# Moving four cached-value products of the samples in between the first attention units

## The chip, the cores and the metric

The kernel runs on one core of a Trainium2 chip, in one launch. The metric is the device time of that core in microseconds (us). A profiled execution has a span, from its first to its last instruction, and its own time a little above it.

## The reference

One step of a one-layer decoder: a prompt of 1024 tokens and eight samples of one token each, every sample with a paged cache of 1024 past keys and values. Half of the mixing heads are gated linear attention (GLA), the other half "diff" attention with two softmax maps per head; then an output projection, a hierarchical mixture of experts and a final norm.

```
w = probs(q1, k1) - lam * probs(q2, k2)              # diff_attend, 4 heads
o = einsum('bqhk,bkhv->bqhv', w, v)
...
# prompt: causal, blocks of 128 queries
# samples: keys = cache pages + the new key, vals = cache pages + the new value
past_v = cache_v[l, page_table].reshape(dec_b, past_len, DIFF_HEADS, DIFF_V_DIM)
xs, ks_, vs_, ss = hybrid_layer(xs, p, lam, lam_init, state_gla[l], past_k, past_v)
```

The change concerns the last line's product of the samples' weights with `past_v`.

## The kernel before

**Products of the cached values.** Eight samples with eight pages each make 64 pages of 256 KB. They are used four at a time, in sixteen products (`value_quad(k)`, k = 0 to 15, L2598 to L2609): product k takes page k % 8 of the samples 0 to 3 (k below 8) or 4 to 7. It is four float32 matmuls of 128x8 weights (the exponentials `dsc`) by 128x512 values; each shows twice in the trace, so one product is eight rows of L2607. Products 0 to 7 add up in PSUM bank 6, 8 to 15 in bank 7.

**Where the pages lie and who loads them.** Three buffers `vq` are used in turn: the first in `mix_reg`, the other two in `kv[:, 0]` and `kv[:, 1]` (`VBUF`, L496). SyncE (SP) loads the pages in one loop in order (L757 to L771): for each product it waits until the product that last used the buffer is done (`s_vq` against `VBEFORE[k] + 1`), reads four page numbers, and issues four DMAs. From product 4 on, the buffer of product k was last used by product k - 3. Behind the loop, on the same queue, stand the nine stores of the new values (L778), the loads of the output weights' last two parts (L753, called by `load_wo`), and, once GpSimd (POOL) has put the samples' attention together (L960 to L964), two loads of the prompt's rows (L802).

**The order on TensorE (PE).** The program's PE part is one list in program order, and a wait in it holds everything behind it. Products 0 to 2 stand in the projection of the keys; then `project(DVG, after=between_values)` computes the values in nine steps: eight of 24 matmuls of 128x512, and for the samples' rows a short step (L2437). After each step come a transposition of keys (L2481, L2482) and the products named in `QUADS_AT`:

```
QUADS_AT = [(3,), (4,), (5, 6), (7,), (8, 9), (10,), (11, 12), (13,), (14, 15)]
```

Then the attention of the prompt runs over units u = 0 to 31 (block i = u // 4 of 128 queries, head u % 4), with ten more rounds to drain. In round u, PE computes the two score maps of unit u (L2739, and the mask L2742), transposes the combined weights of unit u - 2 (`fill`, L2687), and multiplies those of unit u - 3 by the values (L2755) into bank 6 or 7, by the block's parity. VectorE (DVE) takes the maxima of unit u (L1902), and combines the two maps of unit u - 1 (L1978 to L1982); ScalarE (ACT) takes the exponentials (L1329) and copies the transposed weights (L1307). From u = 11 on, each round also carries a piece of the output projection (`early_product`, 12 or 24 matmuls of 128x512, bank 5).

**What becomes of the products.** In round 0 DVE waits for all sixteen and masks both banks by head into `vmask` (L1990, two instructions). In rounds 1 and 3 PE multiplies them by two selectors (L2764, two float32 matmuls each, four rows), into bank 7; in rounds 2 and 4 DVE copies the 8x512 results out (L1996: `out1`, `out2`). `out2` releases POOL's five instructions and, on PE, the values of block 1 in bank 7 (round 7). In rounds 6 and 9, ACT and one round later DVE convert the output weights' last parts (`split_wo`, L1247 and L1842).

Of the kernel before, what the change touches and what calls it, by code (L numbers as in the profile page):

```python
# [15 lines left out]
ALU = mybir.AluOpType  # L16
# [3 lines left out]
P = 128  # L20
# [3 lines left out]
NB = 8  # L24
T = SEQ + NB
NT = SEQ // P
H = 4
DK, DV = 64, 128
# [3 lines left out]
NPG = PAST // PAGE  # L32
# [44 lines left out]
def proj_units():  # L77

    units = []
    for g, (kind, _, w) in enumerate(GROUPS):  # L80
# [4 lines left out]
        else:  # L85
# [5 lines left out]
UNIT_AT = {u: i for i, u in enumerate(UNITS)}  # L91
UNITS_TO = [sum(1 for u in UNITS if u[0] <= g) for g in range(len(GROUPS))]

DEC = {n: i + 1 for i, n in enumerate(("max", "exp_in", "sums", "new_in", "weights", "masked", "out1", "out2",
                                       "normed"))}
EARLY = 6
DEC_AT = 21
# [3 lines left out]
VQ = 2 * NPG  # L101
# [61 lines left out]
def build(nc, I, O):  # L163
    ctx = ExitStack()
    with ctx:
# [3 lines left out]
        def sem(name):  # L169
            return ctx.enter_context(nc.semaphore(name))  # L170

        ps = ctx.enter_context(nc.psum_tensor("ps", [P, 8, 512], F32))
# [65 lines left out]
        gt = sb("gt", [P, 2, 512])  # L238
# [7 lines left out]
        kv = sb("kv", [P, 2, 2048])  # L246
# [20 lines left out]
        dtmp = dsm[:, 68:132].rearrange("p (m b) -> p m b", m=8)  # L267
        vq = [v.rearrange("p (j c) -> p j c", j=4) for v in
              (mix_reg[:, 6 * T:6 * T + 2048], kv[:, 0], kv[:, 1])]
        vmask = kv[:, 0, 0:1024].rearrange("p (s c) -> p s c", s=2)  # L270
        vout = kv[0:NB, 1].rearrange("p (s c) -> p s c", s=4)
        dmx = sb("dmx", [P, NB * 8])
        dmb = sb("dmb", [P, NB * 8])
# [4 lines left out]
        lsel = sb("lsel", [P, 2, 12])  # L278
        lhead = sb("lhead", [P, H])
# [149 lines left out]
        s_dec = sem("decode_vector_steps")  # L429
# [3 lines left out]
        s_vq = sem("value_products")  # L433
        s_vs = sem("values_by_sample")
# [1100 lines left out]
        def _(dve):  # L1535
# [105 lines left out]
            for u in range(4, 12):  # L1641
# [3 lines left out]
                if u == 6:  # L1645
                    dve.wait_ge(s_par, 16 * N_PAR)
                    dve.tensor_scalar(glag[:], glag[:], SC, None, ALU.mult).then_inc(s_glag, 1)
                    for i in range(2):
                        ins = dve.tensor_tensor_reduce(kv[:, 1, DK * i:DK * i + DK], lams[:, 2 * i], lams[:, 2 * i + 1],
                                                       1.0, 0.0, ALU.mult, ALU.add, lamw[:, i:i + 1])  # L1650
# [66 lines left out]
            for p in range(2):  # L1717
# [27 lines left out]
                for c in range(NT + 1):  # L1745
                    if c < NT:
                        n = p * NT + c
# [10 lines left out]
                    if c >= 1:  # L1758
                        n = p * NT + c - 1
# [3 lines left out]
                        for h in range(2):  # L1763
                            hp = slice(64 * h, 64 * h + 64)
                            ins = dve.scalar_tensor_tensor(
                                sbd[hp, p, h, :], sbd[hp, p, h, :], es[hp, P * c - 1:P * c],
                                ps[hp, 3, P * h:P * h + P], ALU.mult, ALU.add)
# [168 lines left out]
            for u in range(UN + 11):  # L1936
# [28 lines left out]
                if u % H == 2 and 0 <= (u - 18) // H < EARLY:  # L1965
                    t = (u - 18) // H
# [6 lines left out]
                if 1 <= u <= UN:  # L1973
                    v = u - 1
# [9 lines left out]
                if u - 1 in WO_AT:  # L1984
                    split_wo(2 + WO_AT.index(u - 1))

                if u == 0:
                    dve.wait_ge(s_vq, VQ)
                    for s in range(2):
                        ins = dve.tensor_tensor(vmask[:, s].rearrange("p (h v) -> p h v", h=H),  # L1990
                                                ps[:, 6 + s, :].rearrange("p (h v) -> p h v", h=H),
                                                lhead[:].unsqueeze(2).to_broadcast([P, H, DV]), ALU.mult)
                    ins.then_inc(s_dec, 1)
                if u in (2, 4):
                    dve.wait_ge(s_vs, u // 2)
                    dve.tensor_copy(vout[:, u // 2 - 1], ps[0:NB, 7, :]).then_inc(s_dec, 1)  # L1996
                if u == 12:
                    dve.wait_ge(s_g1, 32)
                    link(dve.tensor_scalar(gbc[:], gbc[:], SC, None, ALU.mult))
# [366 lines left out]
        def _(pe):  # L2366
# [231 lines left out]
            def value_quad(k):  # L2598
                half, g = k // NPG, k % NPG
                if k == 0:  # L2600
                    pe.wait_ge(s_deca, 1)
                    pe.wait_ge(s_osr, 1)
                if g == 0:
                    pe.matmul(ps[:, 6 + half, :], zer16[:], hTh[:, 0, 0:512], start=True, stop=False)
                pe.wait_ge(s_vp[VBUF[k]], 64 * VNTH[k])
                for j in range(4):
                    ins = pe.matmul(ps[32 * j:32 * j + 8, 6 + half, :], dsc[:, 4 * half + j, g, :], vq[VBUF[k]][:, j],  # L2607
                                    start=False, stop=g == NPG - 1)
                ins.then_inc(s_vq, 1)  # L2609
# [16 lines left out]
            for u in range(UNIT_AT[(DKG, 3, 2)] - 3, UNIT_AT[(DKG, 3, 2)] + 1):  # L2626
                pe.wait_ge(s_ev[BANK[u]], NTH[u])
            pe.wait_ge(s_ml, NT + 1)
            QUADS_AT = [(3,), (4,), (5, 6), (7,), (8, 9), (10,), (11, 12), (13,), (14, 15)]

            def between_values(t, _):
                natural(t + 1, KNAT[t], kdh, kdl)
# [59 lines left out]
            def early_product(t, q):  # L2692

                half, part = q // 2, q % 2
                cs = slice(512 * half, 512 * half + 512)
                pe.wait_ge(s_wol, KC // 2)
                if 2 * t + half and not part:
                    pe.wait_ge(s_x1, 2 * t + half)
                if part:
                    pe.wait_ge(s_ml, MIXED + t + 1)  # L2700
                for k in range(4 * part, 4 * part + 4):
                    ins = split_mm(ps[:, 5, :], mixh[:, k, span(t)], mixl[:, k, span(t)], wo_hl[k // 4][0][:, k % 4, cs],
                                   wo_hl[k // 4][1][:, k % 4, cs], k == 0, k == KC - 1)
                if part:
                    ins.then_inc(s_om, 1)
# [20 lines left out]
            for u in range(UN + 10):  # L2726
                if u < UN:
                    i, h = u // H, u % H
                    n = (i + 1) * P
                    if u >= 2:  # L2730
                        pe.wait_ge(s_p, 2 * (u - 1) if u < 16 else 2 * u)
                    q = slice(P * i, P * i + P)
                    for c in range(0, n, 512):
                        ks = slice(c, min(n, c + 512))
                        own = ks.stop == n
                        for part, (lh, rh) in enumerate(((qdh, kdh), (qdh, kdl), (qdl, kdh))):
                            for m in range(2):
                                hp = slice(DK * m, DK * m + DK)
                                pe.matmul(scores(u, m)[:, ks], lh[hp, h, q], rh[hp, h, ks], start=part == 0,  # L2739
                                          stop=part == 2 and not own)  # L2740
                    for m in range(2):
                        pe.matmul(scores(u, m)[:, P * i:P * i + P], identb[:], maskb[:], start=False,  # L2742
                                  stop=True).then_inc(s_qk, 1)
                if 2 <= u < UN + 2:
                    fill(u - 2, 0)
                if 3 <= u < UN + 3:
                    v = u - 3
                    i, h = v // H, v % H
                    pe.wait_ge(s_wTe, FILL0[v + 1])
                    if h == 0 and i == 1:  # L2750
                        pe.wait_ge(s_dec, DEC["out2"])
                    if h == 0 and i >= 2:
                        pe.wait_ge(s_ml, MIXED + i - 1)
                    for j in range(i + 1):
                        ins = pe.matmul(ps[:, 6 + i % 2, DV * h:DV * h + DV], wT[:, v % 2, j], vd[:, j, DV * h:DV * h + DV],  # L2755
                                        start=j == 0, stop=j == i)
                    ins.then_inc(s_pv, 1)
                if u in (1, 3):
                    m = u // 2
                    pe.wait_ge(s_dec, DEC["masked"])  # L2760
                    if m:
                        pe.wait_ge(s_dec, DEC["out1"])
                    for s in range(2):
                        ins = pe.matmul(ps[0:NB, 7, :], lsel[:, m, 4 - 4 * s:12 - 4 * s], vmask[:, s], start=s == 0,  # L2764
                                        stop=s == 1)
                    ins.then_inc(s_vs, 1)
                if 2 <= u < UN + 2 and fills(u - 2) > 1:
                    fill(u - 2, 1)
                if u % H == 2 and 0 <= (u - 10) // H < NT:
                    attn_transpose((u - 10) // H)  # L2770
                if 0 <= (u - 11) // H < EARLY:
                    early_product((u - 11) // H, (u - 11) % H)
                if u % H == 3 and 0 <= (u - 19) // H < EARLY:
                    early_transpose((u - 19) // H, 0)
                if u == UN + 4:
                    product(EARLY, 0)
                if u == UN + 8:
                    product_part(0)
                if u % H == 0 and 0 <= (u - 20) // H < EARLY:
                    early_transpose((u - 20) // H, 1)  # L2780
                if u == UN + 8:
                    product_part(1)
                if u % H == 1 and 0 <= (u - 21) // H < EARLY:
                    early_router((u - 21) // H)
                if u == UN + 4:
                    product(EARLY, 1)
                if u == UN + 6:
                    pe.wait_ge(s_dec, DEC["normed"])
                    for h in range(H):
                        ins = pe.transpose(ps[:, 6, NB * h:NB * h + NB], dod[:, DV * h:DV * h + DV], ident[0:NB, 0:NB])  # L2790
                    ins.then_inc(s_mT, 1)
                if u == UN + 9:
                    product_sum()
# [217 lines left out]
```

## Time and profile before

| what | us |
|---|---|
| median of 3 runs | 898.94 |
| the runs | 892.56, 901.09, 898.94 |
| the profiled execution: time | 899.62 |
| the profiled execution: span | 897.9 |
| PE busy in the span | 785.7 |
| DVE busy in the span | 563.9 |
| ACT busy in the span | 440.5 |

Times of rows count from the start of the span. PE is busy 88% of it; the attention units start at 397.8. Busy time of PE is that of overlapping matmuls, so the end of one row and the start of the next say more than its duration. "PEclk" is the share of the full TensorE clock that was granted (1.0 is 2.4 GHz, 0.5 is 1.2 GHz). Rows with "SPq" are DMA issues of SyncE: the first issue's start, and the time to the last one's end. What stands in brackets is the idle time before a row and what ended it.

### The profile page before, as it was taken

Reading aid. Unit: us, or ns where it says so; the run is one execution under the profiler, and the core shown is the slowest. Engines: PE = TensorE matmul, PEld = TensorE weight load, DVE = VectorE, ACT = ScalarE, POOL = GpSimd, SP = SyncE. Lnnn points to the kernel's source line nnn. Section 1 sums busy time; section 2 is a strip of 40 time slices with the busy share of each in tenths; the row PEclk is TensorE's granted clock in tenths of the full one; section 3 lists DMA queues with packets and bytes.
Section 4 is the critical chain, followed back from the end, with each engine's and each line's share of the span. In section 5 each row is a group of like instructions: output and inputs, shape, how many; then the busy total and the mean of one; then the engine's idle time right before and its main releaser. Section 6 shows DMA issues by size and latency. Waiting matters only on the chain. (4 is left out here: it accounts for less than half of the span.)

```text
span 897.9 us, 16425 instructions
## 1 busy us (share of the span) xinstructions
PE 785.7 (88%) x6255; PEld 495.7 (55%) x6255; DVE 563.9 (63%) x924; ACT 440.5 (49%) x852; POOL 247.9 (28%) x168
## 2 busy tenths in 40 slices
PE   4999989859899999986899999987199999998884
PEld 3666634335456653423456666634188878776641
DVE  6643559767354452128777877355858777787748
ACT  6432012456763321226567766443236767876723
POOL 3112986730225000002000100000132554434304
PEclk9999989979999999988999999988589999999998
DMA  9415794701013357893111111135569899999764
GB/s 315 104 51 147 250 299 144 241 0 48 0 51 98 83 175 248 258 303 133 47 48 72 71 51 68 49 119 208 170 217 338 298 280 307 303 336 342 219 210 189
DMA packets 98691, 154.70 MB, mean 172 GB/s; under 512 B 13573, under 2 KB 63301, under 8 KB 98610
## 3 DMA queue, kind: packets, MB, share of 16 engines
q1 hardware_dynamic: 91266, 132.97, 44.5%
q0 software_dynamic: 5728, 16.94, 7.5%
q10 hardware_dynamic: 1616, 3.70, 1.1%
q8 instruction: 51, 0.84, 0.4%
q14 instruction: 30, 0.25, 0.1%
HBM read 128.97 MB, written 27.48 MB: 174 GB/s over the span
## 5 line engine op out<-in xcount | busy, mean ns | idle before, releaser
L922 POOL TENSOR_TENSOR kv<-kv,gt 128x1024 f32<-128x1024 f32 x32 | 79.7, 2518 | 51.5 <-DMA kv<-in_cache_k 51.5
L2369 PE MATMUL ps<-hT_reg,w_reg 128*128 128x344 f16 x280 | 86.6, 309 | 0.0
L2371 PE MATMUL ps<-hT_reg,w_reg 128*128 128x344 f16 x280 | 86.5, 309 | 0.0
L2370 PE MATMUL ps<-hT_reg,w_reg 128*128 128x344 f16 x280 | 86.5, 309 | 0.0
L950 POOL TENSOR_TENSOR rst<-rst,neghalf 128x1 f32<-128x1 f32 (+3 forms) x27 | 24.7, 917 | 215.0 <-DVE rst L1883 215.0
L986 POOL DMA_INDIRECT sum_scratch<-kv,dest x23 | 60.6, 2636 | 78.2 <-DMA sum_scratch<-kv,dest 72.4
L2369 PE MATMUL ps<-w_reg,hT_reg 128*128 128x512 f16 x192 | 73.3, 382 | 1.9 <-ACT kv L1164 1.9
L2370 PE MATMUL ps<-w_reg,hT_reg 128*128 128x512 f16 x192 | 73.0, 380 | 0.0
L2371 PE MATMUL ps<-w_reg,hT_reg 128*128 128x512 f16 x192 | 73.0, 380 | 0.0
L1902 DVE TENSOR_REDUCE mxs<-ps 128x1 f32<-128x640 f32 (+7 forms) x48 | 45.7, 952 | 32.7 <-PE ps L2742 32.6
L1329 ACT ACTIVATE hT_reg<-ps,mxn 128x128 f32<-128x128 f32 (+7 forms) x64 | 47.1, 740 | 18.5 <-DVE mxn L1903 17.1
L2369 PE MATMUL ps<-hT_reg,dg_reg 128*128 128x128 f16 (+5 forms) x256 | 53.6, 236 | 2.0 <-DVE hT_reg L2196 2.0
L1627 DVE TENSOR_REDUCE gbc<-kv 128x16 f32<-128x1024 f32 x32 | 38.9, 1214 | 25.5 <-POOL kv L922 25.5
L2369 PE MATMUL ps<-hT_reg,mix_reg 128*128 128x128 f16 (+4 forms) x256 | 53.1, 235 | 1.4 <-DVE mix_reg L2036 0.8
L2370 PE MATMUL ps<-hT_reg,dg_reg 128*128 128x128 f16 (+5 forms) x256 | 53.5, 235 | 0.0
L2370 PE MATMUL ps<-hT_reg,mix_reg 128*128 128x128 f16 (+4 forms) x256 | 53.1, 235 | 0.0
L2371 PE MATMUL ps<-hT_reg,mix_reg 128*128 128x128 f16 (+4 forms) x256 | 53.0, 234 | 0.0
L974 POOL DMA_INDIRECT hT_reg<-h_scratch,tok x25 | 31.6, 1262 | 65.9 <-PE ps L2864 38.6
L2369 PE MATMUL ps<-w_reg,mix_reg 128*128 128x512 f16 x128 | 49.3, 385 | 0.0
L2370 PE MATMUL ps<-w_reg,mix_reg 128*128 128x512 f16 x128 | 49.0, 383 | 0.0
L2371 PE MATMUL ps<-w_reg,mix_reg 128*128 128x512 f16 x128 | 49.0, 383 | 0.0
L1307 ACT ACTIVATE hT_reg<-ps 128x512 f32<-128x512 f32 (+3 forms) x48 | 23.4, 488 | 47.0 <-PE ps L2687 46.0
(437 smaller groups left out, 2071.6 us busy)
## 6 DMA issues: line engine op xcount, KB each, us to landing
kv<-in_cache_k SPq DMA_DIRECT2D x64, 256.0 KB, 3.2
w_reg<-in_w_gate SPq DMA_DIRECT2D x16, 1024.0 KB, 6.9
w_reg<-in_w_up SPq DMA_DIRECT2D x16, 1024.0 KB, 13.4
w_reg<-in_w_down SPq DMA_DIRECT2D x16, 1024.0 KB, 14.3
w_reg<-in_w_in SPq DMA_DIRECT2D x12, 1024.0 KB, 7.1
mix_reg<-in_cache_v SPq DMA_DIRECT2D x32, 256.0 KB, 3.1
kv<-in_cache_v SPq DMA_DIRECT2D x32, 256.0 KB, 3.0
mix_reg<-in_x_prompt SPq DMA_DIRECT2D x8, 512.0 KB, 8.5
```

The source lines that it names most:

```text
L922: pool.tensor_tensor(pg, pg, qbc[:, b % 2].unsqueeze(1).to_broadcast([P, 2, 512]), ALU.mult).then_inc(s_kq, 1)
L950: pool.tensor_tensor(rst[pr, cr], rst[pr, cr], neghalf[pr, cr], ALU.pow).then_inc(s_rs, 1)
L974: pool.indirect_dma_start(out=xg[0:r, e % 2, g, :], out_offset=None, in_=h2d[:, :], in_offset=rows_at, bounds_check=T, oob_is_err=False).t ...
L986: pool.indirect_dma_start(out=sumd[:, :], out_offset=bass.IndirectOffsetOnAxis(ap=dest[0:r, 2 * e + g:2 * e + g + 1], axis=0), in_=yb[0:r, ...
L1307: act.activation(wT[:, v % 2, 4 * f:4 * f + w], ps[:, 4, 0:P * w].rearrange("p (j q) -> p j q", j=w), ACT.Copy).then_inc(s_wTe, 1)
L1329: act.activation(prob[:, u % 3, m, 0:n], scores(u, m), ACT.Exp, scale=DK ** -0.5 * ISC2, bias=mxn[:, u % 2, m:m + 1], accum_out=rsum[:, i ...
L1627: dve.tensor_reduce(dsc[:, b, 2 * s:2 * s + 2], kv4[:, s].rearrange("p (g m d) -> p g m d", g=2, m=8), AX, ALU.add).then_inc(s_kh, 1)
L1902: link(dve.tensor_reduce(mxs[:, u % 2, ms], sc, AX, ALU.max))
L2369: pe.matmul(out, lh, rh, start=start, stop=False)
L2370: pe.matmul(out, lh, rl, start=False, stop=False)
L2371: return pe.matmul(out, ll, rh, start=False, stop=stop)
```

## The change

The products 3 to 11 stand one behind each of the nine steps of the values; 12, 13 with 14, and 15 stand in rounds 0, 1 and 2 of the attention, behind the scores. The mask of bank 6 stays in round 0 and no longer waits for the products of bank 7; the mask of bank 7 moves to round 2. The selectors move from rounds 1 and 3 to 3 and 5 and write bank 5 (free until the first `early_product`), the copies of their results from rounds 2 and 4 to 4 and 6. The mask of bank 6 goes to `gt[:, 0]`, that of bank 7 to the upper half of what it used. The values of block 0 wait for the first mask, those of block 1 for the second, and the first `early_product` waits for `out2`. SyncE's program, the loads' order and the conditions on which they wait are as they were.

```
-DEC = {... "weights", "masked", "out1", "out2", ...}
+DEC = {... "weights", "first_masked", "masked", "out1", "out2", ...}
-        vmask = kv[:, 0, 0:1024].rearrange("p (s c) -> p s c", s=2)
+        vmask = [gt[:, 0], kv[:, 0, 512:1024]]
 # DVE
-                if u == 0:
-                    dve.wait_ge(s_vq, VQ)
-                    for s in range(2):
-                        ins = dve.tensor_tensor(vmask[:, s]..., ps[:, 6 + s, :]..., lhead..., ALU.mult)
-                    ins.then_inc(s_dec, 1)
-                if u in (2, 4):
-                    dve.wait_ge(s_vs, u // 2)
-                    dve.tensor_copy(vout[:, u // 2 - 1], ps[0:NB, 7, :]).then_inc(s_dec, 1)
+                if u in (0, 2):
+                    half = u // 2
+                    dve.wait_ge(s_vq, NPG * (half + 1))
+                    dve.tensor_tensor(vmask[half]..., ps[:, 6 + half, :]..., lhead..., ALU.mult).then_inc(s_dec, 1)
+                if u in (4, 6):
+                    dve.wait_ge(s_vs, u // 2 - 1)
+                    dve.tensor_copy(vout[:, u // 2 - 2], ps[0:NB, 5, :]).then_inc(s_dec, 1)
 # PE
-            QUADS_AT = [(3,), (4,), (5, 6), (7,), (8, 9), (10,), (11, 12), (13,), (14, 15)]
+            QUADS_AT = [(3 + t,) for t in range(NT + 1)]
+            LATE_QUADS = {0: (12,), 1: (13, 14), 2: (15,)}
...
+                if t == 0 and q == 0:                      # early_product
+                    pe.wait_ge(s_dec, DEC["out2"])
...
+                for k in LATE_QUADS.get(u, ()):            # round u, behind the scores
+                    value_quad(k)
...
+                    if h == 0 and i == 0:
+                        pe.wait_ge(s_dec, DEC["first_masked"])
                     if h == 0 and i == 1:
-                        pe.wait_ge(s_dec, DEC["out2"])
+                        pe.wait_ge(s_dec, DEC["masked"])
-                if u in (1, 3):
-                    m = u // 2
+                if u in (3, 5):
+                    m = u // 2 - 1
...
-                        ins = pe.matmul(ps[0:NB, 7, :], lsel[:, m, ...], vmask[:, s], ...)
+                        ins = pe.matmul(ps[0:NB, 5, :], lsel[:, m, ...], vmask[s], ...)
```

## Rows read from the trace of the kernel before

**Rows 1.** Windows: stretch, its length, busy time by engine, PEclk, DMA share, GB/s.
```profile
340.00:397.80 57.80, 55.43 (x364) 22.55 (x357) 10.26 (x20) 11.26 (x16) 0.00 (x0) 1.00 0.83 262
397.80:404.00 6.20, 4.98 (x28) 1.17 (x26) 2.92 (x9) 1.61 (x8) 0.00 (x0) 0.54 1.03 354
404.00:417.00 13.00, 8.67 (x66) 4.11 (x62) 10.03 (x26) 5.88 (x24) 5.08 (x5) 0.89 0.27 110
417.00:440.00 23.00, 17.05 (x103) 10.32 (x102) 17.85 (x37) 14.37 (x43) 1.54 (x2) 0.81 0.35 115
```

**Rows 2.** Timeline of PE, end of the values: start, length, instruction [idle before].
```profile
352.99 1.04 PE L2607 MATMUL ps<-kv,gbc 128*8 128x512 f32 x8
353.85 1.04 PE L2607 MATMUL ps<-mix_reg,gbc 128*8 128x512 f32 x8
...
391.04 1.04 PE L2607 MATMUL ps<-kv,gbc 128*8 128x512 f32 x8
...
393.41 1.04 PE L2607 MATMUL ps<-kv,gbc 128*8 128x512 f32 x8
396.82 1.04 PE L2607 MATMUL ps<-mix_reg,gbc 128*8 128x512 f32 x8 [2.37 <-DMA mix_reg<-in_cache_v]
397.80 0.34 PE L2739 MATMUL ps<-dg_reg 64*128 64x128 f16 x6
```

**Rows 3.** Timeline of SP's DMA issues, the last products' pages and what follows.
```profile
380.21 8.60 SPq L770 DMA_DIRECT2D kv<-in_cache_v  x8
389.57 3.61 SPq L770 DMA_DIRECT2D mix_reg<-in_cache_v  x4
393.22 6.09 SPq L778 DMA_DIRECT2D out_v_prompt<-dg_reg  x8
...
400.14 1.01 SPq L753 DMA_DIRECT2D w_reg<-in_w_out  x2
```

**Rows 4.** DMA issues of 389:393 and 400:401: count, size, us to landing.
```profile
mix_reg<-in_cache_v SPq DMA_DIRECT2D x4, 256.0 KB, 3.4
...
w_reg<-in_w_out SPq DMA_DIRECT2D x2, 1024.0 KB, 6.7
```

**Rows 5.** Timeline of PE, rounds 1 to 6 of the attention.
```profile
400.34 3.58 PE L2764 MATMUL ps<-kv,lsel 128*8 128x512 f32 x4 [1.22 <-DVE kv L1990]
...
404.83 0.48 PE L2739 MATMUL ps<-dg_reg 64*128 64x128 f16 x6
...
406.18 0.33 PE L2687 MATMUL ps<-ident,hT_reg 128*128 128x128 f32 x1 [0.66 <-DVE hT_reg L1982]
...
406.86 1.88 PE L2764 MATMUL ps<-kv,lsel 128*8 128x512 f32 x4
408.67 0.50 PE L2739 MATMUL ps<-dg_reg 64*128 64x256 f16 x6
...
411.64 0.50 PE L2739 MATMUL ps<-dg_reg 64*128 64x256 f16 x6
...
415.13 0.48 PE L2687 MATMUL ps<-ident,hT_reg 128*128 128x128 f32 x2 [2.77 <-DVE hT_reg L1982]
```

**Rows 6.** Timeline of DVE, rounds 4 to 12.
```profile
409.43 0.69 DVE L1902 TENSOR_REDUCE mxs<-ps 128x2 f32<-128x512 f32 x1 [1.40 <-PE ps L2742]
...
411.02 0.67 DVE L1996 COPY kv<-ps 8x512 f32<-8x512 f32 x1
...
412.93 0.89 DVE L1980 SCALAR_TENSOR_TENSOR comb<-rinv,rsum,lamw 128x1 f32<-128x1 f32 x1
...
419.05 0.22 DVE L1980 SCALAR_TENSOR_TENSOR comb<-rinv,rsum,lamw 128x1 f32<-128x1 f32 x1
...
438.81 1.23 DVE L1902 TENSOR_REDUCE mxs<-ps 128x2 f32<-128x1024 f32 x1 [4.03 <-PE ps L2742]
```

**Rows 7.** Timelines of ACT and POOL, rounds 4 to 6.
```profile
417.18 1.91 ACT L1247 ACTIVATE w_reg<-w_reg 128x2048 f16<-128x2048 f32 x1
...
411.77 1.03 POOL L960 TENSOR_TENSOR gs_reg<-dg_reg,dsm 8x512 f32<-8x512 f32 x1 [104.48 <-DVE kv L1996]
```

More of the change, by code:

```diff
@@ L92 @@
 UNITS_TO = [sum(1 for u in UNITS if u[0] <= g) for g in range(len(GROUPS))]
-DEC = {n: i + 1 for i, n in enumerate(("max", "exp_in", "sums", "new_in", "weights", "masked", "out1", "out2",
+DEC = {n: i + 1 for i, n in enumerate(("max", "exp_in", "sums", "new_in", "weights", "first_masked", "masked", "out1", "out2",
                                        "normed"))}
@@ L1985, in _ @@
                     split_wo(2 + WO_AT.index(u - 1))
-                if u == 0:
-                    dve.wait_ge(s_vq, VQ)
-                    for s in range(2):
-                        ins = dve.tensor_tensor(vmask[:, s].rearrange("p (h v) -> p h v", h=H),
-                                                ps[:, 6 + s, :].rearrange("p (h v) -> p h v", h=H),
-                                                lhead[:].unsqueeze(2).to_broadcast([P, H, DV]), ALU.mult)
-                    ins.then_inc(s_dec, 1)
-                if u in (2, 4):
-                    dve.wait_ge(s_vs, u // 2)
-                    dve.tensor_copy(vout[:, u // 2 - 1], ps[0:NB, 7, :]).then_inc(s_dec, 1)
+                if u in (0, 2):
+                    half = u // 2
+                    dve.wait_ge(s_vq, NPG * (half + 1))
+                    dve.tensor_tensor(vmask[half].rearrange("p (h v) -> p h v", h=H),
+                                      ps[:, 6 + half, :].rearrange("p (h v) -> p h v", h=H),
+                                      lhead[:].unsqueeze(2).to_broadcast([P, H, DV]), ALU.mult).then_inc(s_dec, 1)
+                if u in (4, 6):
+                    dve.wait_ge(s_vs, u // 2 - 1)
+                    dve.tensor_copy(vout[:, u // 2 - 2], ps[0:NB, 5, :]).then_inc(s_dec, 1)
                 if u == 12:
@@ L2763, in _ @@
                     for s in range(2):
-                        ins = pe.matmul(ps[0:NB, 7, :], lsel[:, m, 4 - 4 * s:12 - 4 * s], vmask[:, s], start=s == 0,
+                        ins = pe.matmul(ps[0:NB, 5, :], lsel[:, m, 4 - 4 * s:12 - 4 * s], vmask[s], start=s == 0,
                                         stop=s == 1)
```

## The prediction

> **What bounds the kernel now.** I read the windows first, then the timelines of PE, of SP's issues and of DVE around 397.8, where the values' stage ends and the attention begins. In the windows [rows 1] the reader should see four stretches with different limits. Up to 397.8 PE is busy 55.4 of 57.8 us at the full clock: PE sets the pace. From 397.8 to 404 the granted clock is 0.54, and PE is slow and waits. From 404 to 440 DVE is the busier relative to its waits, and PE has gaps (8.7 busy of 13.0, 17.1 of 23.0). PE's timeline [rows 2] shows the end of the values: products 13 and 14 start on time, 15 waits 2.37 for its pages, and the attention starts at 397.80. SP's timeline [rows 3] is the one to look at longest: the pages of product 13 and 14 are issued from 380.21 in one run, those of 15 from 389.57, then the stores, then the output weights. SP is at work without a break, so the pages come as fast as it issues them: 389.57 less 380.21 is 9.36 for two products, 4.68 each. PE's timeline of the first rounds [rows 5] shows the selectors at the low clock (3.58) and at the full one (1.88), and from there PE waiting for DVE; DVE's [rows 6] is without a gap from 409.43 until about 434.8, when it waits 4.03 for PE.
>
> **Values' stage.** Four products leave it. One costs 0.86 (353.85 less 352.99) [rows 2], four 3.44. The wait before product 15 leaves as well: 396.82 less 393.41 is 3.41, less the product itself 2.55. So the attention starts 6.0 earlier, at 391.8. Nothing is given back here, because one product in each step needs pages every 6 us or more, and SP brings four in 4.68.
>
> **The pages of 13 to 15.** This is where I expect the gain to go. The change leaves SP's conditions alone: product 13's pages need product 10 done, 14's need 11, 15's need 12. All three of these products are now later. Product 10 stands where 13 stood, 11 where 14 stood. Product 11 starts 0.98 before the attention (397.80 less 396.82), at 390.8, and product 10 another 2.37 before it (393.41 less 391.04), at 388.45 [rows 2]; it is done 1.0 later, at 389.5. From then on SP has twelve issues in a row before it, for 11 is done at 391.8 and 12, whose pages came earlier, at about 393.4. The first issue follows the release by something between 0 and 1.07 (4.68 less the 3.61 of one product's issues [rows 3]); I take 0.7, so 390.2. A product's last issue starts 3.3 behind its first, and lands 3.4 later [rows 4]. That gives 396.9 for product 13, 401.5 for 14 and 406.2 for 15. The same arithmetic puts product 15 of before at 389.57 + 6.7 = 396.3, where the trace has 396.8; so I trust it to half a microsecond. The last pages come 9 us later than before, though PE reaches that point earlier.
>
> **PE in rounds 0 to 3.** PE does the scores of round 0 and product 12 until 393.4, the scores of round 1, waits some 3 for product 13, some 3 to 4 for 14, does the scores of round 2, and waits again until 406.2 for 15. What is queued behind that wait is all of round 2's transposition and all of round 3; DVE stands at the second mask in round 2 for the same release, and ACT has nothing to do but unit 2. The units 0 to 2 have their scores, maxima and exponentials by then, one unit more than before when the selectors were over; this is what softens the loss.
>
> From 406.2 on: product 15 (0.86 at full clock, twice that at half), then the scores, the transposition and the values of round 3. Before these took 406.86 less 404.83, 2.03, with 0.66 of waiting that now goes [rows 5], so 1.4, or about 2.0 at half clock. The second mask (DVE, 0.68, like the copy of 0.67 [rows 6]) is hidden behind them. Then the first selectors: 1.8 (408.67 less 406.86), or 3.5 at half clock, from the row of 3.58. So the scores of round 4, at 408.67 before, start at 410.3 with the full clock and at 413.4 with half: 1.6 to 4.7 later. In the trace the clock was low in just such a stretch, after one wait of 2.37 and with short bursts behind it [rows 1, 2]; now there are three such waits. I take half clock for product 15 and round 3 and a return during the selectors: 3.5 later.
>
> The Trainium skill, "TensorE: Matmul & The Clock Gate", section "HAM oscillation — how this bites in real kernels", says that where short bursts alternate with waits for DMA the array falls back to half rate and each burst begins slow. The 0.54 of the window agrees. Held through round 3 it would give the 4.7, without it the 1.6 would stand.
>
> **Rounds 4 to 12.** DVE has no gap here [rows 6], so what it gets more of is paid. It has the copy `out2` more in this stretch: in round 4 one copy stands where one stood, in round 6 there is now another, 0.67. PE has the second selectors more, in round 5, ahead of the scores of round 6. At 1.8 they fit into PE's own wait of 2.77 of that round [rows 5]. But that wait was long because DVE was slow while POOL worked: L1980 took 0.89 there and 0.22 later [rows 6, 7]. POOL's five instructions now start after `out2` in round 6, so DVE is quick in rounds 4 to 6, reaches the maxima of round 6 before PE has the scores, and idles: between 0 and 2.8, and I take 0.5, since most of the shortened wait still covers 1.8. The slowing itself moves to rounds 7 and 8 and costs there what it cost before: nothing on balance. From round 12 PE's early products set the pace, so what is lost until then is lost to the end.
>
> **Behind the loads on SP.** The stores and the output weights follow later: issues of pages end at 403.2, the weights' start 6.9 behind that (400.14 less 393.22 [rows 3]), 410.1, and land 6.7 later [rows 4], 416.8. ACT took them at 417.18 before without a wait [rows 7], and now comes there some 4 later, about 421. This costs nothing, with 4 to spare. POOL's result, late by the same rounds, releases the loads of prompt rows, which are first used in round 13; hidden. The first `early_product` (round 11) finds `out2` done five rounds earlier.
>
> **Sum.** 3.5 + 0.7 + 0.5 = 4.7 later; bounds 1.6 + 0.7 = 2.3 and 4.7 + 0.7 + 2.8 = 8.2. The profiled execution took 899.62, 0.7 above the median of 898.94; on the median that is 903.6. I forecast 903.6: a little slower, and within 1% (9.0), which is about what a measurement of this kernel can tell from no change.
>
> **Rivals.** *The pages keep up (faster).* If SP had the twelve issues at 3.61 a product and no delay, product 15 would land at 389.5 + 7.2 + 3.3 + 3.4 = 403.4, and with the full clock round 4 would start at 407.5, 1.2 earlier; with the copy 0.5 earlier: 898.4. Only if nothing waited for pages would the 6.0 of the values' stage be kept, less the four products' 3.4 where PE has gaps anyway: 893 to 896. Against it: the order of SP's waits, which is in the code, and the 4.68 that SP shows. *The loss is absorbed.* The rounds up to 6 are a chain of PE, DVE and ACT with waits on all sides; if the unit in advance is worth more than I give it, the time is that of before within 2: 897 to 901. For it: PE's waits of 0.66 and 2.77. *The clock stays low (slower).* If half rate holds until the second selectors are done, product 15, round 3 and both selectors are paid at half: 8.2, 907.2, and if it lasts into the rounds in which PE already ran at 0.81 [rows 1], 909 to 911. It decides once the clock is still down at round 5. For it: three waits in place of one; against it: before, the clock was back within the first selectors and round 2.
>
> **How the numbers follow.** Forecast (901.2 to 906) 0.52; absorbed 0.22; the clock 0.16; pages keep up 0.10. Runs of one kernel spread here from 892.6 to 901.1, so a median of a few can lie 2 or 3 off. The range goes from 896 (absorbed with a low measurement) to 909 (the clock). Over 1% faster, below 890, asks for more than the whole 6.0 of the stage: 0.03. Over 1% slower, above 908: half of the clock's chance and a little of the forecast's upper end, 0.10. The rest, 0.87, lies within 1%.
>
> **What would show it.** In the changed profile: the attention's first scores at about 391.8 (right if between 391 and 393); three waits of PE for DMA at L2607 between 394 and 406, some 9 in all; SP's page issues ending near 403 and the output weights' issue near 410; PEclk at half somewhere in 397 to 411; the scores of round 4 at 410 to 413.5; DVE without long gaps from there. I am wrong if product 15 starts before 402, or if round 4 starts later than before and the kernel still ends earlier, which would mean that something in the attention absorbs more than 3 us.

## The result

Over 15 runs each, the changed kernel took 902.89 (median; 899.6 to 907.86), the kernel before 895.4 (892.05 to 903.54). The ratio is 1.0076, 95% interval 1.0055 to 1.0097: 6.8 us slower on 895.4, between 4.9 and 8.7. That is within the 1% of the forecast, and clear of no change: the prediction took 1% for about what a measurement of this kernel can tell, and fifteen runs tell 0.2%. The profiled execution's span is 902.7 against 897.9.

The prediction's 903.6 hits the median of 902.89 partly by luck. It was counted from 898.94, the median of the first three runs of before, and over fifteen that median is 895.4. The forecast of the difference, 4.7, is a little under the interval's lower end of 4.9.

### The profile page after: what moved, and what is told of

Same layout as the page of the kernel before. It is cut to its first block and busy times, and to the rows that moved or that the text cites. A ratio compares the mean times of both kernels' runs of the same rounds, so it can differ in the third digit from the quotient of the medians.

```text
span 902.7 us, 16427 instructions
## 1 busy us (share of the span) xinstructions
PE 786.9 (87%) x6255; PEld 495.0 (55%) x6255; DVE 560.6 (62%) x924; ACT 440.7 (49%) x852; POOL 247.3 (27%) x168
## 5 line engine op out<-in xcount | busy, mean ns | idle before, releaser
L986 POOL DMA_INDIRECT sum_scratch<-kv,dest x23 | 55.4, 2410 | 79.0 <-DMA sum_scratch<-kv,dest 73.2
L2368 PE MATMUL ps<-hT_reg,dg_reg 128*128 128x128 f16 (+5 forms) x256 | 54.6, 238 | 1.5 <-DVE hT_reg L2195 1.4
L2369 PE MATMUL ps<-hT_reg,dg_reg 128*128 128x128 f16 (+5 forms) x256 | 54.5, 238 | 0.0
L2368 PE MATMUL ps<-hT_reg,mix_reg 128*128 128x128 f16 (+4 forms) x256 | 52.2, 232 | 1.8 <-DVE hT_reg L2195 1.0
L974 POOL DMA_INDIRECT hT_reg<-h_scratch,tok x25 | 34.0, 1359 | 68.0 <-PE ps L2870 38.6
L2369 PE MATMUL ps<-hT_reg,mix_reg 128*128 128x128 f16 (+4 forms) x256 | 52.1, 232 | 0.0
L2370 PE MATMUL ps<-hT_reg,mix_reg 128*128 128x128 f16 (+4 forms) x256 | 52.0, 232 | 0.0
```

What stands on the lines that cost most here:

```text
L974: pool.indirect_dma_start(out=xg[0:r, e % 2, g, :], out_offset=None, in_=h2d[:, :], in_offset=rows_at, bounds_check=T, oob_is_err=False).t ...
L986: pool.indirect_dma_start(out=sumd[:, :], out_offset=bass.IndirectOffsetOnAxis(ap=dest[0:r, 2 * e + g:2 * e + g + 1], axis=0), in_=yb[0:r, ...
L2368: pe.matmul(out, lh, rh, start=start, stop=False)
L2369: pe.matmul(out, lh, rl, start=False, stop=False)
L2370: return pe.matmul(out, ll, rh, start=False, stop=stop)
```

## The profile after

PE's timeline of the changed kernel, with the first product, the tenth, and everything of weight from product 11 on (start, length, instruction, idle before it and what ended it); it answers to [rows 2, 5]:

```profile
306.94 1.04 PE L2606 MATMUL ps<-mix_reg,gbc 128*8 128x512 f32 x8
...
387.78 1.04 PE L2606 MATMUL ps<-kv,gbc 128*8 128x512 f32 x8
...
390.15 1.04 PE L2606 MATMUL ps<-kv,gbc 128*8 128x512 f32 x8
391.12 0.34 PE L2741 MATMUL ps<-dg_reg 64*128 64x128 f16 x6
...
391.61 1.04 PE L2606 MATMUL ps<-mix_reg,gbc 128*8 128x512 f32 x8
392.59 0.34 PE L2741 MATMUL ps<-dg_reg 64*128 64x128 f16 x6
...
396.60 1.89 PE L2606 MATMUL ps<-kv,gbc 128*8 128x512 f32 x8 [3.45 <-DMA kv<-in_cache_v]
400.47 1.90 PE L2606 MATMUL ps<-kv,gbc 128*8 128x512 f32 x8 [1.98 <-DMA kv<-in_cache_v]
...
405.64 1.89 PE L2606 MATMUL ps<-mix_reg,gbc 128*8 128x512 f32 x8 [2.51 <-DMA mix_reg<-in_cache_v]
...
409.27 1.45 PE L2770 MATMUL ps<-gt,lsel 128*8 128x512 f32 x2
410.56 1.02 PE L2770 MATMUL ps<-kv,lsel 128*8 128x512 f32 x2
411.51 0.50 PE L2741 MATMUL ps<-dg_reg 64*128 64x256 f16 x6
...
438.24 0.63 PE L2368 MATMUL ps<-w_reg,mix_reg 128*128 128x512 f16 x1
...
442.24 0.82 PE L2741 MATMUL ps<-dg_reg 64*128 64x512 f16 x6
```

The reader should see the attention starting at 391.12, then three products that each wait for their pages, 7.9 in all, and that take 1.9 where 12 took 1.04: half clock. Round 4 starts at 411.51 and round 12 at 442.24.

SP's issues, which answer to [rows 3]:

```profile
381.18 3.61 SPq L770 DMA_DIRECT2D mix_reg<-in_cache_v  x4
389.60 8.56 SPq L770 DMA_DIRECT2D kv<-in_cache_v  x8
398.93 3.60 SPq L770 DMA_DIRECT2D mix_reg<-in_cache_v  x4
402.57 5.27 SPq L778 DMA_DIRECT2D out_v_prompt<-dg_reg  x8
...
408.42 1.08 SPq L753 DMA_DIRECT2D w_reg<-in_w_out  x2
```

Here is the hole that the kernel before did not have: after product 12's pages, issued by 384.8, SP has nothing to issue until product 10 (387.78 to 388.8 on PE) has freed the buffer of 13, 4.8 later. Twelve issues then follow one another, and end at 402.5 instead of 393.2. Two shorter holes stand ahead of this one (364.60 to 367.53 and 378.04 to 381.18), where SP already waits for products that now come later; products 4 to 11 waited for no page by them.

The windows, as in [rows 1]:

```profile
391.80:397.80 6.00, 2.55 (x24) 0.40 (x16) 2.44 (x8) 1.51 (x8) 0.00 (x0) 0.89 0.88 260
397.80:404.00 6.20, 3.35 (x20) 0.49 (x16) 0.70 (x4) 0.00 (x0) 0.00 (x0) 0.50 0.83 228
404.00:417.00 13.00, 10.46 (x58) 3.53 (x59) 6.08 (x19) 4.66 (x20) 0.00 (x0) 0.76 0.92 339
417.00:440.00 23.00, 14.83 (x89) 9.20 (x90) 20.59 (x40) 15.05 (x45) 8.55 (x6) 0.72 0.30 99
```

From 397.8 to 404 ACT does nothing and DVE 0.7: the whole attention stands behind PE's wait. POOL's five instructions have moved from 404 to 417 into 417 to 440.

DVE and POOL in rounds 4 to 8, which answer to [rows 6, 7]:

```profile
412.27 0.69 DVE L1902 TENSOR_REDUCE mxs<-ps 128x2 f32<-128x512 f32 x1 [2.12 <-PE ps L2744]
...
417.24 0.69 DVE L1902 TENSOR_REDUCE mxs<-ps 128x2 f32<-128x512 f32 x1 [1.00 <-PE ps L2744]
...
418.97 0.67 DVE L1995 COPY kv<-ps 8x512 f32<-8x512 f32 x1
...
420.88 0.89 DVE L1980 SCALAR_TENSOR_TENSOR comb<-rinv,rsum,lamw 128x1 f32<-128x1 f32 x1
...
422.95 3.35 DVE L1842 SCALAR_TENSOR_TENSOR w_reg<-w_reg 128x2048 f16<-128x2048 f32 x1
```
```profile
422.82 1.33 POOL L963 TENSOR_TENSOR gs_reg<-gs_reg,kv 8x512 f32<-8x512 f32 x1
424.23 3.19 POOL L964 TENSOR_TENSOR gs_reg<-gs_reg,kv 8x512 f32<-8x512 f32 x1
```

**How the traces are compared.** Executions drift by some us before the stretch of the change: the first product (L2607 before) starts at 307.96 in the kernel before and at 306.94 here. So times are counted from that product, up to the first scores of rounds 0, 4 and 12. The last two columns split the way from round 4 to round 12 at the first `early_product` of round 11, twelve matmuls of 128x512. Of the kernel before this takes three rows more, the first product, the first `early_product` and the scores of round 12:

```profile
307.96 1.04 PE L2607 MATMUL ps<-mix_reg,gbc 128*8 128x512 f32 x8
...
434.22 0.64 PE L2369 MATMUL ps<-w_reg,mix_reg 128*128 128x512 f16 x1
...
437.73 0.82 PE L2739 MATMUL ps<-dg_reg 64*128 64x512 f16 x6
```

| kernel | first product | round 0 | round 4 | round 12 | product to round 4 | product to round 12 | round 4 to `early_product` | from there to round 12 |
|---|---|---|---|---|---|---|---|---|
| before | 307.96 | 397.80 | 408.67 | 437.73 | 100.7 | 129.8 | 25.6 | 3.5 |
| changed | 306.94 | 391.12 | 411.51 | 442.24 | 104.6 | 135.3 | 26.7 | 4.0 |
| e1, selectors only | 308.36 | 397.91 | 407.20 | 436.42 | 98.8 | 128.1 | 26.5 | 2.7 |
| e2, product 15 only | 306.49 | 393.47 | 403.28 | 434.00 | 96.8 | 127.5 | 26.4 | 4.3 |
| e3, five buffers | 306.31 | 390.12 | 399.87 | 428.91 | 93.6 | 122.6 | 26.4 | 2.7 |
| e4, POOL later | 305.19 | 389.18 | 410.08 | 438.05 | 104.9 | 132.9 | 24.1 | 3.9 |
| e5, e3 and e4 | 312.46 | 396.33 | 406.11 | 434.08 | 93.7 | 121.6 | 23.6 | 4.4 |
| e6, buffers only | 307.83 | 397.75 | 408.62 | 437.65 | 100.8 | 129.8 | 25.6 | 3.5 |
| e7, PE kept busy | 305.69 | 389.70 | 408.40 | 437.44 | 102.7 | 131.8 | 26.4 | 2.7 |

Kernels that differ only behind a point, or in the buffers alone, agree up to it within 0.3: the changed kernel and e4 at round 4, before and e6 throughout, e3 and e5 at round 4. From round 12 to the attention's last scores all run alike, within 0.6; behind them the nine executions take 343.2 to 346.5, before and changed 346.2 and 346.0.

By this the change costs 3.9 up to round 4 and 5.5 up to round 12, and 4.8 over the span, of which drift before the change took back 1.0.

## The experiments

Theory P: the loss comes from the pages of products 13 to 15, which are asked for later and waited for between the first rounds. Theory S: it comes from the later selectors, copies and POOL's instructions behind them.

**e1: the second half of the change alone.**

```
-            QUADS_AT = [(3 + t,) for t in range(NT + 1)]
-            LATE_QUADS = {0: (12,), 1: (13, 14), 2: (15,)}
+            QUADS_AT = [(3,), (4,), (5, 6), (7,), (8, 9), (10,), (11, 12), (13,), (14, 15)]
+            LATE_QUADS = {}
```

> Only the second half of the change: products 12 to 15 stand where they stood before, masks, selectors and copies stand as in the changed kernel. Theory P (the loss comes from the pages of products 13 to 15, asked for later and waited for between the first rounds): nothing here waits for pages in the attention; it starts at about 397.8, round 2 no longer stands behind a mask and a selector at half clock (4.7 us before), the later selectors cost 1 to 2 in rounds 3 to 6, so round 4 starts at 405 to 408 and the time is 0 to 3 us below that of before, ratio 0.997 to 1.000. Theory S (the loss comes from the later selectors, copies and the GpSimd block behind them): 4 to 7 us above before, ratio 1.005 to 1.008, as with the whole change.

Ratio 0.9999 (0.9967 to 1.0032). PE's timeline:

```profile
396.93 1.04 PE L2606 MATMUL ps<-mix_reg,gbc 128*8 128x512 f32 x8 [0.89 <-DMA mix_reg<-in_cache_v]
397.91 0.34 PE L2741 MATMUL ps<-dg_reg 64*128 64x128 f16 x6
...
403.68 1.88 PE L2770 MATMUL ps<-gt,lsel 128*8 128x512 f32 x2
...
407.20 0.69 PE L2741 MATMUL ps<-dg_reg 64*128 64x256 f16 x6
```

The first selectors still fall into half clock (1.88 a pair), but rounds 2 and 3 come first. Round 4 is 1.9 nearer to the first product than before, round 12 1.7. The ratio's interval shuts out the 1.005 to 1.008 of theory S, and it falls: the later selectors, copies and POOL's instructions are not where the loss comes from. A gain of 1.7 is under what the runs resolve.

**e2: product 15 alone moves, into round 1.** On top of e1, `(14, 15)` becomes `(14,)` and `LATE_QUADS = {1: (15,)}`.

> Only product 15 moves, into round 1 behind the scores; 3 to 14 stand as before, masks, selectors and copies as in the changed kernel. Theory P: the products whose completion releases page loads keep their times, so the last pages land at about 396.8 as before; the attention starts at 394.4, does two rounds of scores during that wait, round 4 starts at 402 to 406, and the time is 2 to 5 us below that of before, ratio 0.994 to 0.998. Theory S: the selectors cost the same as in the changed kernel, so the 2.5 us of the wait at most are won back: 2 to 5 us above before, ratio 1.002 to 1.006.

Ratio 1.0011 (0.9982 to 1.0040): the 2 to 5 us that I expected are not in the times. The interval leaves room for 1.6, and the medians alone, 894.09 against 895.89, lie 1.8 apart the other way. The trace agrees with P as far as round 4:

```profile
396.75 1.04 PE L2606 MATMUL ps<-mix_reg,gbc 128*8 128x512 f32 x8 [2.24 <-DMA mix_reg<-in_cache_v]
...
403.28 0.50 PE L2741 MATMUL ps<-dg_reg 64*128 64x256 f16 x6
```

Product 15 starts 90.3 behind the first product, where before it was 88.9, and round 4 is 3.9 nearer than before, but round 12 only 2.3. The table shows where 1.6 went: 0.9 up to the first `early_product`, as in the other kernels with the later copies, and 0.8 in that product, which ran longer at half clock (4.3). Why the times show still less than the trace stays open; one execution is profiled, and the runs of a kernel spread by some 10 or more.

**e3: the whole change with two more page buffers.** The staging areas of the output weights lie idle in this stretch. Product 13's buffer is then free already, 14 waits for 9 and 15 for 10.

```
         vq = [... (mix_reg[:, 6 * T:6 * T + 2048], kv[:, 0], kv[:, 1], stage[0], stage[1])]
-        VBUF = [0 if k < VQ_ONE else (k - VQ_ONE + 1) % 3 for k in range(VQ)]
+        VBUF = [0, 0, 0, 0, 1, 2, 0, 1, 2, 0, 3, 1, 2, 4, 0, 3]
...
+                elif VBUF[k] >= 3:
+                    sp.wait_ge(s_wol, VBUF[k] - 2)
...
+            sp.wait_ge(s_vq, VQ)             # ahead of the output weights' last two parts
```

> The whole change, with two more page buffers (the two staging areas of the output weights, idle in this stretch), so that product 13's pages wait for no product, 14's for product 9 and 15's for product 10. Theory P: the loads run on without a break, the last pages land at 395 to 398, the attention starts at 391.1, PE waits for pages at most 1 to 3 us in all in rounds 1 and 2, round 4 starts at 401 to 404, and the time is 7 to 10 us below the changed kernel's and 1 to 4 below that of before, ratio 0.995 to 0.999. Theory S: no change against the changed kernel, ratio 1.006 to 1.009.

Ratio 0.9949 (0.9920 to 0.9979), faster than before. PE's timeline, then SP's:

```profile
395.77 1.04 PE L2611 MATMUL ps<-w_reg,gbc 128*8 128x512 f32 x8 [0.60 <-DMA w_reg<-in_cache_v]
...
398.05 1.03 PE L2775 MATMUL ps<-gt,lsel 128*8 128x512 f32 x2
398.91 1.02 PE L2775 MATMUL ps<-kv,lsel 128*8 128x512 f32 x2
399.87 0.50 PE L2746 MATMUL ps<-dg_reg 64*128 64x256 f16 x6
```
```profile
383.69 3.60 SPq L774 DMA_DIRECT2D mix_reg<-in_cache_v  x4
388.59 4.21 SPq L774 DMA_DIRECT2D w_reg<-in_cache_v  x4
```

Same products in the same places, and only the buffers and the conditions of the loads differ: the waits for pages, 7.9, become 0.6, the selectors run at the full clock, round 4 comes 11 earlier than in the changed kernel and round 12 12.7 (135.3 less 122.6). By the ratios (0.9949 against 1.0076) it is some 11 us. This is more than I expected (7 to 10); the clock stayed up too, with 1.03 and 1.02 for the selectors here and 1.45 and 1.02 in the changed kernel, and 1.3 of the 12.7 lies in the first `early_product` (2.7 against 4.0). P holds.

**e4: POOL's five instructions later.** They move behind POOL's second root of the attention's mean squares (round 13); SP's loads of prompt rows wait for `out2` instead of them, and DVE waits for them where it first writes over their operands.

```
-            pool.wait_ge(s_dec, DEC["out2"])
-            ... five instructions ...
-            for r in REQ[:REQ.index(("f", 0))]:
+            for n, r in enumerate(REQ[:REQ.index(("f", 0))]):
+                if n == 2:
+                    pool.wait_ge(s_dec, DEC["out2"])
+                    ... five instructions ...
                 power(*r)
```

> The whole change, with GpSimd's five instructions on the samples' values moved behind its second root of the attention's mean squares (round 13), out of the rounds in which VectorE sets the pace; the loads of prompt rows wait for the copies instead. Theory P with the prediction's 'nothing on balance' for the slowing of VectorE beside GpSimd: the slowing is a real cost in either kernel, here it is gone, 2 to 3 us below the changed kernel, ratio to before 1.004 to 1.006, pages' waits unchanged. A rival that sees the whole loss in this slowing: 5 us below the changed kernel, ratio 1.000 to 1.003. If VectorE has slack there: no change, 1.0076.

Ratio 1.0023 (0.9989 to 1.0057). It lies in the 1.000 to 1.003 that I gave to the rival, and the interval holds both this and the 1.004 to 1.006 that I expected, so the trace has to decide. From round 4 (410.08) to round 12 (438.05) it takes 28.0 where the changed kernel takes 30.7; up to round 4 nothing differs:

```profile
410.08 0.50 PE L2744 MATMUL ps<-dg_reg 64*128 64x256 f16 x6
...
438.05 0.82 PE L2744 MATMUL ps<-dg_reg 64*128 64x512 f16 x6
```

So DVE's slowing beside POOL is a cost where DVE sets the pace, 2.4 to 2.8 here, nearly all of it ahead of the first `early_product` (24.1 against 26.7). PE still waits for pages (8.8 in all) and round 4 stays as it was, and e3 turns the loss into a gain with POOL in place, so the rival that sees the whole loss here falls. It is also hardly what the change added: before, the same five instructions ran in rounds 4 to 6. What moving them would be worth in the kernel before, no run shows.

**e5: e3 and e4 together.**

> The version that the first runs point to: the whole change, the two more page buffers, and GpSimd's five instructions behind its second root. Theory P, with the slowing of VectorE as a cost of its own: both gains add, 2 to 3 us below the five buffers alone, round 4 starts at 399 to 402, round 12 26 to 27.5 later (28 with the block moved alone), ratio to before 0.990 to 0.993. If the slowing is hidden once the pages keep up: as the five buffers alone, 0.995.

Ratio 0.9918 (0.9890 to 0.9946): 7.4 us on 898.16, the lowest ratio here, though its interval overlaps that of e3. Round 4 to round 12 takes 28.0:

```profile
402.02 1.04 PE L2614 MATMUL ps<-w_reg,gbc 128*8 128x512 f32 x8 [0.62 <-DMA w_reg<-in_cache_v]
...
406.11 0.50 PE L2749 MATMUL ps<-dg_reg 64*128 64x256 f16 x6
...
434.08 0.82 PE L2749 MATMUL ps<-dg_reg 64*128 64x512 f16 x6
```

Round 4 is not at 399 to 402, since this execution was 6.2 behind e3's at the first product (312.46 less 306.31); from there it is 93.7, as in e3. From round 4 to 12 I expected 26 to 27.5 and the trace has 28.0, so the gain of moving POOL is 1.0 in the trace (122.6 to 121.6) where e4 had 2.4. The rest went to the clock: up to the first `early_product` it takes 23.6 where e3 takes 26.4, 2.8 less, but in that product, whose matmuls all took 0.38 in e3 and some 0.63 here, 4.4 instead of 2.7. The times fit a sum of both gains, but do not tell it well from e3's gain alone.

**e6: the two buffers in the kernel before.** The edit of e3, and nothing of the change.

> The kernel before with the two more page buffers and nothing of the change: products, masks, selectors and copies stand where they stood. Theory P: SP's issue of the pages (4.7 us a product) sets when the last ones land, so they land where they did, product 15 starts at 395 to 397.5, and the time is that of before within 2 us, ratio 0.998 to 1.001; the gain of the five buffers with the change then needs both. A rival, that the buffers are worth their gain alone: ratio 0.994 to 0.996.

Ratio 0.9985 (0.9951 to 1.0019):

```profile
396.77 1.04 PE L2612 MATMUL ps<-w_reg,gbc 128*8 128x512 f32 x8 [1.76 <-DMA w_reg<-in_cache_v]
...
408.62 0.50 PE L2744 MATMUL ps<-dg_reg 64*128 64x256 f16 x6
```

The last pages land where they did, because SP's issue sets that (the last four from 389.43, before from 389.57), and round 4 is at 100.8. The ratio's interval reaches into the rival's 0.994 to 0.996; the trace decides, with round 12 at 129.8 in both kernels. The buffers show no worth by themselves: the change needs them, and they need the change.

**e7: PE kept busy while it waits.**

```
+            def keep_busy():
+                for _ in range(10):
+                    pe.matmul(ps[:, 5, :], zer16[:], zer16[:].unsqueeze(1).to_broadcast([P, 4, P]), start=True, stop=True)
...
                 for k in LATE_QUADS.get(u, ()):
+                    if k > 12:
+                        keep_busy()
                     value_quad(k)
```

> The whole change, with ten matmuls of zeros (128x512, into the bank that the selectors write later) ahead of each of the products 13, 14 and 15, in the time in which PE waits for pages. It leaves nothing out and only keeps PE busy. The prediction's term for the clock: 1.6 later with the full clock, 4.7 with half, so with the clock kept up the products 13 to 15 take 0.9 each, the selectors 1.8, and round 4 starts 1.5 to 3 earlier than in the changed kernel, ratio to before 1.004 to 1.007. If the clock is not what costs there: round 4 as in the changed kernel or later by what the zeros take, ratio 1.0076 or more. The pages' times stay.

Ratio 1.0046 (1.0018 to 1.0074). PE's timeline and two windows:

```profile
396.02 2.33 PE L2730 MATMUL ps<-zer 128*128 128x512 f16 x10
399.37 1.05 PE L2606 MATMUL ps<-kv,gbc 128*8 128x512 f32 x8 [1.02 <-DMA kv<-in_cache_v]
...
404.28 1.04 PE L2606 MATMUL ps<-mix_reg,gbc 128*8 128x512 f32 x8 [1.21 <-DMA mix_reg<-in_cache_v]
...
408.40 0.50 PE L2745 MATMUL ps<-dg_reg 64*128 64x256 f16 x6
```
```profile
397.80:404.00 6.20, 4.25 (x29) 1.35 (x27) 1.23 (x5) 0.00 (x0) 0.00 (x0) 1.00 0.78 265
404.00:417.00 13.00, 11.02 (x80) 4.79 (x82) 8.23 (x24) 6.79 (x26) 0.39 (x1) 1.00 0.81 299
```

The pages come when they did in the changed kernel (product 15 at 98.6 from the first product, there 98.7), but the granted clock stays at 1.00, and in the trace work that does nothing makes the kernel faster: round 4 is 1.9 nearer, round 12 3.5. The ratio is where I expected it (1.004 to 1.007), but its interval overlaps that of the changed kernel (1.0055 to 1.0097). Only the 1.9 is shown to come from the waits: from round 4 on both kernels stand at the full clock and run the same instructions.

## Why the prediction was right, point by point

- **Values' stage, 6.0 earlier.** Round 0 came at 84.2 from the first product instead of 89.8: 5.7, and products 4 to 11 waited for no page. Right.
- **The pages.** Landing was put at 396.9, 401.5 and 406.2; the products started at 396.60, 400.47 and 405.64, the attention itself 0.7 earlier than put. SP's issues were to end near 403 and did at 402.5; the output weights were put at 410.1 and came at 408.42, because the stores were issued faster. The three waits came to 7.9 where some 9 were put; 14 waited less (1.98), since 13 took 1.9 ahead of it. The step that carried the forecast held to a microsecond, and e3 shows it to be the cause: with the loads' conditions eased, the loss turns into a gain.
- **PE up to round 4, 3.5 later (1.6 to 4.7).** Measured 3.9. The clock was as said: half in the window from 397.8 to 404, back during the selectors (1.45 for the first pair, 1.02 for the second). Products 13 and 14 had it too, which I had not counted and which costs nothing itself, since the wait for the next pages stands behind each. e7 gives the full-clock case, 2.0 (102.7 less 100.7), against the 1.6 of the lower bound.
- **Rounds 4 to 12, 1.2 later.** Measured 1.7 (30.7 less 29.1). Up to the first `early_product` it is 26.7 against 25.6 (438.24 less 411.51; 434.22 less 408.67 before), 1.2 as put; in e1, e2, e3 and e7, with the same copies, selectors and POOL, it is 0.8 to 1.0. DVE's idle time ahead of round 6's maxima was 1.00, where 0.5 was put. The rest is that product's own twelve matmuls, 4.0 against 3.5, more of them at half clock; this term was missing. The clock there goes both ways (2.7 in e1, e3 and e7, 4.3 in e2), so the 1.7 is in part luck of this execution.
- **The slowing beside POOL moves and costs the same.** It moved to rounds 6 to 8, where L1980 took 0.89 and the conversion L1842 3.35; the one of round 10 took 2.28. e1, which has it in the same rounds, needs 26.5 from round 4 to the first `early_product` (433.74 less 407.20) where before needed 25.6; 0.7 of these 1.0 is the copy, so little is left: on balance nothing to 0.3, as put, if the copy costs its whole length. e4 shows what I left unsaid, that it is worth removing.
- **Behind the loads.** ACT took the output weights at 419.16, where about 421 was put, and without a wait: their later loads cost nothing, as said.
- **The sum, 4.7 later.** The traces say 5.5 at round 12, the runs 6.8 (4.9 to 8.7), which 5.5 fits. The sum was too small by 0.4 up to round 4 and by 0.5 in the first `early_product`; what else the runs hold, the traces of one execution each do not settle.
- **The rivals.** Pages that keep up: excluded by SP's waits, as argued, and worth 7.2 (129.8 less 122.6) in e3's trace once the waits are eased, where 3 to 6 were put on it; the runs of e3 say 4.6 (1.9 to 7.2). A clock down past round 5: no, it was back for the second pair of selectors. (The prediction's 907.2 for it is 907.1 by its own terms, 898.94 and 8.2.) A loss absorbed: no; after round 12 all of it reached the end.

Of the change's 5.5, 2.0 are left in e7 (131.8 less 129.8). Of the other 3.5, 1.9 lie ahead of round 4 and come from the clock that falls in the waits. 1.7 lie behind it, 1.3 of them in the first `early_product`, and are not shown to come from the waits: e2, which stood at the full clock at round 4 after one wait of 2.24, is as slow there as the changed kernel (4.3 and 4.0), e1 and e3 as quick as e7 (2.7). What decides on the clock at that product, no run here settles. The Trainium skill, "TensorE: Matmul & The Clock Gate", section "HAM oscillation — how this bites in real kernels", says that where short bursts alternate with waits for DMA the array falls back to half rate; the runs agree, with 0.50 from 397.8 to 404 here and 1.00 in e7, where the waits are filled.

## What to carry to other kernels

When work is moved later, list the loads whose buffers it frees: a consumer moved past its turn delays the next load, and a stream bound by its issue (4.7 us for four pages here) does not catch up. Moving consumers into another stage pays together with buffers enough to let the loads run on; here the buffers alone gave nothing, the moved products alone a loss of 0.8%, both together gave a gain of 0.5%, and with GpSimd's work out of VectorE's busiest rounds 0.8%. The waits of PE here cost their own length and then the half clock behind them (1.9 us up to round 4), so a wait in a stage of short bursts is to be priced at both. And a clock that falls or not at one later product (2.7 to 4.4 for the same twelve matmuls) can hide or feign a gain in the trace of one execution: split the stretch there before reading a difference.

## What was not expected

- Ten matmuls of zeros ahead of each waiting product, 7.0 us of work without use, made the changed kernel faster in the trace, by 3.5 us, of which 1.9 by the clock in the waits. The ratio to the kernel before was 1.0046 instead of 1.0076, with intervals that overlap.
- DVE's conversion of 128x2048 took 3.35 beside POOL's last two instructions and 2.28 alone, and the last of these 3.19 instead of the 1.25 that it took before the change. The rows read as if the two took turns: the conversion, begun at 422.95, ends at 426.30, 2.15 behind the end of POOL's fourth instruction (422.82 and 1.33, so 424.15), and POOL's fifth ends at 427.42, 1.12 behind the end of the conversion. Either is then about as long as alone, and what looks like work side by side is waiting. In e4, with POOL elsewhere, the conversion takes 2.28 both times; the order in which the two wait for each other no run was made to test.
